# Moving the tiles of one product by 64 bytes, and those behind them by 128

## The chip, the cores and the metric

The kernel runs on the 8 cores of one Trainium2 chip, every core on its own 128 of the 1,024 positions. No core waits for another. The metric is the device time in microseconds of the slowest core.

## The reference, cut to what matters

One residual block in float32: a norm, one wide projection, gated linear attention (branch A) beside sliding-window attention (branch B), gates, an output projection and an MLP.

```
hn = rmsnorm(h, norm_mix);  proj = hn @ w_in        # q|k|v|g|alpha of A, q|k|v of B, two gates
k_to_end = k * exp(total - cum)                      # keys decayed to the end of their chunk
states   = scan(state * exp(decay) + k_to_end^T @ v) # state that each chunk starts from
o        = o_intra + q_dec @ states
merged   = sigmoid(gate_a) * A + sigmoid(gate_b) * B;  h += merged @ w_out
h       += relu(rmsnorm(h) @ w_up)^2 @ w_down
```

A core needs the state from all positions ahead of its own. It does not compute the values of the history: the state is (keys decayed to the end)^T @ (history @ w_v), taken as G @ w_v with G = history^T @ keys, a 1,024 x 512 matrix. G is the product that the change is about.

## The kernel before

**Products.** Each float32 factor is split in a high part and a remainder, both of type float32r, and a product is three matmuls: high by high, high by low, low by high (`three`, lines 1035 to 1037). The first operand of a matmul stands still in TensorE (it is loaded by a weight load, PEld in the profile), the second streams through. In a row of the trace the streaming tile stands first and the stationary one behind it: `ps<-w_hi,gt_hi` has gt_hi loaded and w_hi streaming.

**Weights.** They come as 148 pieces of 128 x 1,024 numbers (512 KB, 4,096 bytes for each partition; 8 of the pieces are history). SyncE issues all their transfers in one order (line 488) into 29 homes: `w_raw` (6), `w_gates` (3), `w_gt` (8) and `w_more` (12), each free once VectorE has read what was there. ScalarE copies a piece into one of 5 slots of `w_hi` (line 512), VectorE writes the remainder to `w_lo` (line 750), TensorE streams both. The table `STEPS` sets one order of steps for all engines.

**G and its readers.** Steps ("G", 0) to ("G", 7) make G, a block of 128 rows each, in PSUM. ScalarE writes the high part to `gt_hi` (line 675), VectorE the remainder to `gt_lo` (line 927), 16,384 bytes of each partition for either. Four V pieces then read G: in each, after 6 matmuls of 512 columns for the own values, 24 matmuls of 256 columns have a 128 x 128 block of `gt_hi` or `gt_lo` stationary, 96 in all. After the last of them the space becomes `w_gt`, which holds later weight pieces.

**Layout.** SBUF is laid out by hand: tiles are stacked in the order of the calls of `sb`, and tiles that live at different times share space, each stack in a region of its own behind a tile that only holds room (`hold_...`). In the built kernel nearly every large tile starts on a multiple of 2,048 bytes of its partition: w_raw at 18,432, w_hi at 43,008, w_lo at 63,488, gt_hi and w_gt at 106,496, w_gates at 153,600, w_more at 178,176. Blocks within tiles are 512 bytes or a multiple of it. Of the operands of TensorE two tiles lie otherwise, at 128 past a multiple of 512: `k_end0` (16,512), whose transposes are line 1208, and `ones` (17,536), the stationary operand of line 1074.

Of the kernel before, what the change touches and what calls it, by code (L numbers as in the profile page):

```python
# [20 lines left out]
F32 = mybir.dt.float32  # L21
# [7 lines left out]
P = 128  # L29
# [3 lines left out]
KB = D_MODEL // P  # L33
# [4 lines left out]
GLA_HEADS, DK, DV, RANK = 4, 128, 256, 16  # L38
# [59 lines left out]
PIECE = 1024  # L98
# [11 lines left out]
RAWS_GT, RAWS_MORE = 8, 12  # L110
# [3 lines left out]

OUT_PARTS = [slice(0, HALF), slice(HALF, HALF + HALF // 2), slice(HALF + HALF // 2, D_MODEL)]
WARM = 14
K_WITH_LOW = 5
SQUARES_BEFORE = 3

# [94 lines left out]
def program(nc, xt, xh, x_own, consts, wt, wga, wa2, params, out):  # L214
    with ExitStack() as ctx:
        def sb(name, shape, dt=F32, stack=ctx):
            return stack.enter_context(nc.sbuf_tensor(name, shape, dt))
# [28 lines left out]
        with ExitStack() as region:  # L246
            xg = [sb("xg_hi", [P, KB, SEQ], F32R, region), sb("xg_lo", [P, KB, SEQ], F32R, region)]
        with ExitStack() as region:
            gt = [sb("gt_hi", [P, KB, GLA_HEADS * DK], F32R, region),
                  sb("gt_lo", [P, KB, GLA_HEADS * DK], F32R, region)]  # L250
            qT_hi = sb("qT_hi", [P, KB, P], F32R, region)
            kT_hi = sb("kT_hi", [P, 2, 2 * P], F32R, region)
            act_s = [sb("act_s_hi", [P, KB, P], F32R, region), sb("act_s_lo", [P, KB, P], F32R, region)]
            silu = sb("silu", [P, GLA_HEADS * DV], F32, region)
            gate_a = sb("gate_a", [P, D_MODEL], F32, region)
            o_tok = sb("o_tok", [P, GLA_HEADS, DV], F32, region)
            gate_b = sb("gate_b", [P, D_MODEL], F32, region)
        with ExitStack() as region:
            sb("hold_gates", [P, 2 * KB * GLA_HEADS * DK + KB * P + 2 * 2 * P + 2 * KB * P], F32, region)
            w_gates = sb("w_gates", [P, 3, PIECE], F32, region)  # L260
        with ExitStack() as region:
            sb("hold_gt_q", [P, 2 * KB * GLA_HEADS * DK + KB * P + 2 * 2 * P], F32, region)
            qT_lo = sb("qT_lo", [P, KB, P], F32R, region)
            kT_lo = sb("kT_lo", [P, 2, 2 * P], F32R, region)
        with ExitStack() as region:
            w_gt = sb("w_gt", [P, RAWS_GT, PIECE], F32, region)
            merged = sb("merged", [P, D_MODEL], F32, region)
            sb("hold_kT", [P, 2 * 2 * P], F32, region)
            act_m = [sb("act_m_hi", [P, KB, P], F32R, region), sb("act_m_lo", [P, KB, P], F32R, region)]
            x_res = sb("x_res", [P, D_MODEL], F32, region)  # L270
            act_h = [sb("act_h_hi", [P, KB, P], F32R, region), sb("act_h_lo", [P, KB, P], F32R, region)]
            h1 = sb("h1", [P, D_MODEL], F32, region)
        with ExitStack() as region:
            sb("hold_gt", [P, RAWS_GT, PIECE], F32, region)
            out_tok = sb("out_tok", [P, D_MODEL], F32, region)
            sb("hold_kT2", [P, 2 * 2 * P], F32, region)
            act_u = [sb("act_u_hi", [P, 2, 4, P], F32R, region), sb("act_u_lo", [P, 2, 4, P], F32R, region)]
            u_tok = sb("u_tok", [P, 2, HALF], F32, region)
# [117 lines left out]
        def wait_lo(eng, m):  # L396
            eng.wait_ge(lo_done, m + 1)
# [632 lines left out]
        def _(pe):  # L1030
# [53 lines left out]
            pe.wait_ge(const_set, 2)  # L1084
            for _ in range(WARM):
                t_.matmul(ps[:, 7, 0:P], ones[:], ones[:], start=True, stop=True)
            pe.wait_ge(wa_lo, 1)
            def k_block(h, g, k):
                c = slice(g * HALF, (g + 1) * HALF)
                return three(ps[:, k_banks(h) + g, :], weights(FIRST[("K", h)], k, P), (xg[0][:, k, c], xg[1][:, k, c]),  # L1090
                             k == 0, k == KB - 1)

            def first_block(k):

                w = weights(0, k, P)
                o = [ps[:, k_banks(0) + g, :] for g in range(2)]
                x = [[xg[part][:, k, g * HALF:(g + 1) * HALF] for g in range(2)] for part in range(2)]
                pe.wait_ge(w0_hi, 1)
                for g in range(2):
                    t_.matmul(o[g], w[0], x[0][g], start=k == 0, stop=False)  # L1100
                for g in range(2):
                    t_.matmul(o[g], w[0], x[1][g], start=False, stop=False)
                pe.wait_ge(w0_lo, 1)
                for g in range(2):
                    t_.matmul(o[g], w[1], x[0][g], start=False, stop=False)

            for k in range(KB):
                low_rank(k)
                if k < HALVED:
                    first_block(k)  # L1110
                elif k < K_WITH_LOW:
                    wait_lo(pe, 0)
                    for g in range(2):
                        k_block(0, g, k)
            for k in range(K_WITH_LOW, KB):
                for g in range(2):
# [327 lines left out]
```

## Time and profile before

| | |
|---|---|
| median of 3 runs | 345.45 us (345.37 to 346.18) |
| profiled execution | 345.37 us, of which the slowest core's span is 343.6 us |
| spans of the 8 cores | 342.2 to 343.6 us |
| granted TensorE clock | 0.999 to 1.0 of full speed on every core |
| busy: PE, weight loads, DVE, ACT | 337.6, 273.2, 279.0, 247.0 us |
| DMA | 83.21 MB, mean 242 GB/s |

PE is TensorE's matmuls, PEld its weight loads, DVE VectorE, ACT ScalarE, SP SyncE. The profile is of one execution on its slowest core, core 6. A matmul's recorded duration covers its way through the pipeline, so that durations of neighbours overlap; how fast matmuls follow each other is read from their starts.

### The profile page before, as it was taken

To read this page: it belongs to the slowest core of one execution; us is meant where nothing else is said; L and a number is where in the kernel's file an instruction comes from. 1 tells how busy PE (TensorE), PEld (TensorE's weight loads), DVE (VectorE), ACT (ScalarE), POOL (GpSimd) and SP (SyncE) were. 2 spreads that over 40 slices of the span, in tenths; PEclk is the share of its full clock that TensorE was granted. 3 is DMA by queue.
4 is the path that set the end of the run, shared out by engine and by line. 5 is a ranking of instruction groups with operands and counts; after the bars stand their busy time and mean duration, and the time that the engine had idled before them with its cause. 6 is when DMAs were issued, how large, how long until landed. Compare 5 with 4: busy or idle time off the path is not lost.

```text
span 343.6 us, 4440 instructions; the slowest of 8 cores (342.2 to 343.6 us)
## 1 busy us (share of the span) xinstructions
PE 337.6 (98%) x1624; PEld 273.2 (80%) x1624; DVE 279.0 (81%) x337; ACT 247.0 (72%) x335; POOL 1.0 (0%) x7
## 2 busy tenths in 40 slices
PE   8899999999999999999999999999999999999996
PEld 7577788888788888888887568787788888888885
DVE  2699699868986574558589966989999989998894
ACT  4796779757965454632959688877889888888880
POOL 0000000000000000000000000000000000000000
PEclk9999999999999999999999999999999999999999
DMA  7999433350998846659549999999999999999701
GB/s 188 296 282 259 147 122 126 122 171 17 274 319 282 249 157 197 178 186 292 191 125 284 325 340 327 341 324 326 318 332 332 336 286 340 336 328 320 249 2 61
DMA packets 23781, 83.21 MB, mean 242 GB/s; under 512 B 2768, under 2 KB 3152, under 8 KB 23760
## 3 DMA queue, kind: packets, MB, share of 16 engines
q1 hardware_dynamic: 22896, 81.47, 74.9%
q10 hardware_dynamic: 864, 1.46, 1.3%
q8 instruction: 13, 0.21, 0.3%
q14 instruction: 8, 0.07, 0.1%
HBM read 82.40 MB, written 0.52 MB: 241 GB/s over the span
## 4 chain that ended last, share of the span: by engine, by line
PE 86%; DVE 6%; DMA 3%; ACT 2%; issue 1%; SPq 1%; DVEq 0%
PE ps L1035 26%; PE ps L1037 25%; PE ps L1036 25%; DMA w_raw<-xt 3%; DVE w_lo L750 2%; PE ps L1314 1%; PE ps L1304 1%; PE ps L1337 1%; ACT xg_hi L536 1%; PE ps L1181 1%; PE ps L1285 1%; PE ps L1282 1%; PE ps L1138 1%; DVE t_e L833 1%; PE ps L1065 1%
## 5 line engine op out<-in xcount | busy, mean ns | idle before, releaser
L750 DVE TENSOR_TENSOR w_lo<-w_raw,w_hi 128x1024 fp32r<-128x1024 f32 (+1 forms) x63 | 73.7, 1207 | 7.0 <-ACT w_hi L512 7.0
L512 ACT ACTIVATE w_hi<-w_raw 128x1024 fp32r<-128x1024 f32 (+1 forms) x63 | 64.7, 1044 | 16.7 <-PE ps L1037 16.6
L512 ACT ACTIVATE w_hi<-w_more 128x1024 fp32r<-128x1024 f32 x41 | 43.0, 1059 | 7.8 <-PE ps L1037 7.6
L750 DVE TENSOR_TENSOR w_lo<-w_more,w_hi 128x1024 fp32r<-128x1024 f32 x41 | 48.5, 1218 | 0.1
L750 DVE TENSOR_TENSOR w_lo<-w_gt,w_hi 128x1024 fp32r<-128x1024 f32 x32 | 37.9, 1218 | 2.4 <-ACT w_hi L512 2.4
L1035 PE MATMUL ps<-w_hi,xo_hi 128*128 128x512 f32 x96 | 38.7, 403 | 0.0
L512 ACT ACTIVATE w_hi<-w_gt 128x1024 fp32r<-128x1024 f32 x32 | 33.4, 1060 | 6.1 <-PE ps L1037 5.9
L1036 PE MATMUL ps<-w_lo,xo_hi 128*128 128x512 f32 x96 | 37.5, 391 | 0.0
L1037 PE MATMUL ps<-w_hi,xo_lo 128*128 128x512 f32 x96 | 37.5, 390 | 0.0
L1035 PE MATMUL ps<-w_hi,act_h_hi 128*128 128x512 f32 x64 | 25.9, 405 | 0.0
L1035 PE MATMUL ps<-w_hi,act_u_hi 128*128 128x512 f32 (+1 forms) x68 | 25.8, 380 | 0.0
L1036 PE MATMUL ps<-w_lo,act_u_hi 128*128 128x512 f32 (+1 forms) x68 | 25.6, 377 | 0.0
L1037 PE MATMUL ps<-w_hi,act_u_lo 128*128 128x512 f32 (+1 forms) x68 | 25.6, 377 | 0.0
L1037 PE MATMUL ps<-w_hi,act_h_lo 128*128 128x512 f32 x64 | 25.1, 391 | 0.0
L1036 PE MATMUL ps<-w_lo,act_h_hi 128*128 128x512 f32 x64 | 25.0, 390 | 0.0
L1035 PE MATMUL ps<-xg_hi,w_hi 128*128 128x512 f32 x60 | 23.9, 398 | 0.0
L1037 PE MATMUL ps<-xg_hi,w_lo 128*128 128x512 f32 x60 | 23.4, 390 | 0.0
L1036 PE MATMUL ps<-xg_lo,w_hi 128*128 128x512 f32 x60 | 23.4, 389 | 0.0
L1035 PE MATMUL ps<-kend,w_hi 128*128 128x512 f32 x56 | 22.1, 395 | 0.0
L1037 PE MATMUL ps<-kend,w_lo 128*128 128x512 f32 x56 | 21.8, 390 | 0.0
L1036 PE MATMUL ps<-kend,w_hi 128*128 128x512 f32 x56 | 21.8, 389 | 0.0
L1035 PEld LDWEIGHTS ps<-w_hi,xo_hi 128*128 128x128 f32 x96 | 18.0, 188 | 4.6 <-issue 0.7
(225 smaller groups left out, 681.5 us busy)
## 6 DMA issues: line engine op xcount, KB each, us to landing
w_raw<-wt SPq DMA_DIRECT2D x57, 512.0 KB, 6.5
w_more<-wt SPq DMA_DIRECT2D x41, 512.0 KB, 18.4
w_gt<-wt SPq DMA_DIRECT2D x32, 512.0 KB, 16.5
w_gates<-wt SPq DMA_DIRECT2D x9, 512.0 KB, 4.9
w_raw<-xt SPq DMA_DIRECT2D x8, 512.0 KB, 8.9
w_raw<-xh SPq DMA_DIRECT2D x6, 448.0 KB, 6.3
w_gates<-xh SPq DMA_DIRECT2D x2, 448.0 KB, 8.4
w_raw<-wt SPq DMA_DIRECT2D x2, 256.0 KB, 6.7
```

The lines of the kernel that those rows point to most:

```text
L512: a.activation(w_hi[:, m % SLOTS, 0:size], raw_piece(n, size), ACT.Copy).then_inc(hi_done, 1)
L536: a.activation(xg[0][:, k, c], raw_piece(x_at(k))[:, c], ACT.Copy, scale=cols[:, C_MIX + k:C_MIX + k + 1]).then_inc(x_hi, 1)
L750: v.tensor_tensor(w_lo[:, s, 0:size], raw_piece(w_at(m), size), w_hi[:, s, 0:size].bitcast(F32), ALU.subtract).then_inc(lo_done, 1)
L833: v.tensor_tensor_scan(e[:, P + 1:], t_b[:, P:SEQ - 1], t_a[:, P:SEQ - 1], 0.0, ALU.add, ALU.subtract).then_inc(scanned, 1)
L1035: t_.matmul(o, x[0], w[0], start=start, stop=part, skip_group_check=part)
L1036: t_.matmul(o, x[0], w[1], start=False, stop=part, skip_group_check=part)
L1037: return t_.matmul(o, x[1], w[0], start=False, stop=stop or part, skip_group_check=part)
L1065: ins = t_.matmul(ps[:, g, :], cut, xg[part][:, k, c], start=k == 0 and part == 0, stop=k == KB - 1 and part == 1)
L1138: ins = t_.matmul(ps[:, 4 + g, :], w_a2[:, i * DK:(i + 1) * DK], a_low[:, g * HALF:(g + 1) * HALF], start=True, stop=True)
L1181: ins = t_.transpose(blocks(6 + j // 4)[:, j % 4], t_e[:, i % 2, (j + 1) * P:(j + 2) * P], ident)
L1282: t_.matmul(o, masked[:, h], v_tok[:, h], start=True, stop=False, skip_group_check=True)
L1285: ins = t_.matmul(o[r], q_dec[:, h, r], state[:, c, h], start=False, stop=True, skip_group_check=True)
```

## The change

Ahead of `gt_hi` stands a new tile of 16 numbers (64 bytes), and another one behind `gt_lo`. Both halves of G so start 64 bytes later, at 106,560 and 122,944, and everything stacked behind them in that region 128 bytes later. The other regions that share this space get the same 128 bytes, so that what overlapped before still overlaps and nothing else does: `w_gt` moves from 106,496 to 106,624, `w_gates` from 153,600 to 153,728, and `qT_hi`, `kT_hi`, `qT_lo`, `kT_lo`, `act_s`, `silu`, `gate_a`, `gate_b`, `o_tok`, `merged`, `act_m`, `x_res`, `act_h`, `h1`, `out_tok`, `act_u` and `u_tok` by 128 bytes as well. `w_raw`, `w_hi`, `w_lo`, `xo`, `xg`, `kend`, `w_more` and all else stay. Nothing reads or writes the new tiles. On every engine the instructions, their shapes, their order and what they wait for are the same as before; only addresses differ.

```diff
+GT_OFF = 16
...
         with ExitStack() as region:
+            sb("gt_off", [P, GT_OFF], F32, region)
             gt = [sb("gt_hi", [P, KB, GLA_HEADS * DK], F32R, region),
                   sb("gt_lo", [P, KB, GLA_HEADS * DK], F32R, region)]
+            sb("gt_end", [P, GT_OFF], F32, region)
             qT_hi = sb("qT_hi", [P, KB, P], F32R, region)
...
         with ExitStack() as region:
-            sb("hold_gates", [P, 2 * KB * GLA_HEADS * DK + KB * P + 2 * 2 * P + 2 * KB * P], F32, region)
+            sb("hold_gates", [P, 2 * GT_OFF + 2 * KB * GLA_HEADS * DK + KB * P + 2 * 2 * P + 2 * KB * P], F32, region)
             w_gates = sb("w_gates", [P, 3, PIECE], F32, region)
         with ExitStack() as region:
-            sb("hold_gt_q", [P, 2 * KB * GLA_HEADS * DK + KB * P + 2 * 2 * P], F32, region)
+            sb("hold_gt_q", [P, 2 * GT_OFF + 2 * KB * GLA_HEADS * DK + KB * P + 2 * 2 * P], F32, region)
...
         with ExitStack() as region:
+            sb("w_gt_off", [P, 2 * GT_OFF], F32, region)
             w_gt = sb("w_gt", [P, RAWS_GT, PIECE], F32, region)
...
         with ExitStack() as region:
-            sb("hold_gt", [P, RAWS_GT, PIECE], F32, region)
+            sb("hold_gt", [P, 2 * GT_OFF + RAWS_GT * PIECE], F32, region)
             out_tok = sb("out_tok", [P, D_MODEL], F32, region)
```

## Rows read from the trace of the kernel before

**Rows 1.** the page: span of the slowest core, busy time of each engine.

```profile
span 343.6 us, 4440 instructions; the slowest of 8 cores (342.2 to 343.6 us)
...
PE 337.6 (98%) x1624; PEld 273.2 (80%) x1624; DVE 279.0 (81%) x337; ACT 247.0 (72%) x335; POOL 1.0 (0%) x7
```

**Rows 2.** the chain that ended last, merged, 230 to 241 us: start, duration, what.

```profile
230.16 0.70 DVE gate_a L985
...
240.30 0.61 DVE act_m_lo L991
```

**Rows 3.** groups by line and shape: engine, operation, tiles, count | busy us, mean ns.

```profile
L1036 PE MATMUL ps<-kend,w_hi 128*128 128x512 f32 x56 | 21.8, 389 | 0.0
L1036 PEld LDWEIGHTS ps<-w_lo,xo_hi 128*128 128x128 f32 x96 | 18.1, 188 | 3.2
...
L1036 PEld LDWEIGHTS ps<-w_lo,gt_hi 128*128 128x128 f32 x32 | 6.1, 190 | 0.3
```

**Rows 4.** timeline of PE, V step: start, duration; twelve spacings from first to last.

```profile
174.68 0.28 PE L1035 MATMUL ps<-w_hi,gt_hi 128*128 128x256 f32 x1
...
176.11 0.40 PE L1035 MATMUL ps<-w_hi,xo_hi 128*128 128x512 f32 x1
```

**Rows 5.** timeline of PE, last product: thirteen spacings from first to last.

```profile
334.57 0.39 PE L1036 MATMUL ps<-w_lo,act_u_hi 128*128 128x512 f32 x1
...
337.51 0.39 PE L1037 MATMUL ps<-w_hi,act_u_lo 128*128 128x512 f32 x1
```

**Rows 6.** the tile k_end0: count, ns min/median/max, first and last start, forms.

```profile
L584 ACT ACTIVATE k_end<-k_end x4: 239/244/250, 51.5 to 84.7; 128x64 f32<-128x64 f32 x4
L847 DVE TENSOR_TENSOR k_end<-k_end,k_raw x4: 216/220/222, 53.6 to 86.6; 128x64 f32<-128x64 f32 x4
L1208 PEld LDWEIGHTS ps<-const,k_end x4: 109/110/112, 131.4 to 131.9; 128*64 128x64 f32 x4
```

**Rows 7.** line 846, the operation of line 847 on k_dec.

```profile
L846 DVE TENSOR_TENSOR k_dec<-k_dec,k_raw x4: 283/284/285, 53.4 to 86.4; 128x128 f32<-128x128 f32 x4
```

**Rows 8.** line 583, the function of line 584 into k_dec.

```profile
L583 ACT ACTIVATE k_dec<-t_e x4: 293/296/307, 51.3 to 84.5; 128x128 f32<-128x128 f32 x4
```

**Rows 9.** line 1074, weight loads of the tile ones.

```profile
L1074 PEld LDWEIGHTS ps<-x_sqs,ones x4: 188/188/192, 33.1 to 34.2; 128*128 128x128 f32 x4
```

**Rows 10.** stages: PE, PEld, DVE, ACT, POOL busy, clock, DMA share, GB/s.

```profile
183.00:230.00 47.00, 47.00 (x229) 34.39 (x228) 39.17 (x60) 38.81 (x63) 0.00 (x0) 1.00 1.00 328
```

**Rows 11.** the tile w_gt, whole span: its reads by ScalarE and VectorE.

```profile
L512 ACT ACTIVATE w_hi<-w_gt x32: 1040/1062/1073, 201.2 to 328.0; 128x1024 fp32r<-128x1024 f32 x32
L750 DVE TENSOR_TENSOR w_lo<-w_gt,w_hi x32: 1214/1218/1226, 202.3 to 330.3; 128x1024 fp32r<-128x1024 f32 x32
```

**Rows 12.** the tile w_gt, its first eight transfers, issued at 176 to 183 us.

```profile
L488 SPq DMA_DIRECT2D w_gt<-wt x8: 430/586/1378, 176.8 to 181.7; - x8
...
DMA to landing us min/median/max: 6.4/10.1/14.8
```

**Rows 13.** the tile w_more, the last transfer of weights.

```profile
L488 SPq DMA_DIRECT2D w_more<-wt x1: 1392/1392/1392, 308.4 to 308.4; - x1
...
DMA to landing us min/median/max: 18.5/18.5/18.5
```

**Rows 14.** timeline of ScalarE, the reader of that transfer.

```profile
333.92 1.06 ACT L512 ACTIVATE w_hi<-w_more 128x1024 fp32r<-128x1024 f32 x1 [0.30 <-PE ps L1037]
```

**Rows 15.** the tile w_gates, its first transfers, issued at 80 to 90 us.

```profile
L488 SPq DMA_DIRECT2D w_gates<-wt x2: 431/433/435, 83.8 to 84.3; - x2
...
DMA to landing us min/median/max: 6.7/8.3/9.8
```

**Rows 16.** timeline of ScalarE, the first reader of w_gates.

```profile
92.30 1.05 ACT L512 ACTIVATE w_hi<-w_gates 128x1024 fp32r<-128x1024 f32 x1
```

**Rows 17.** stores of the output: KB each, us to landing.

```profile
out<-out_tok ACTq DMA_DIRECT2D x1, 256.0 KB, 2.1
...
out<-out_tok SPq DMA_DIRECT2D x1, 128.0 KB, 1.9
```

## The prediction

> **What bounds the kernel now.** I read the page first, for the spans: 343.6 us on the slowest core, with TensorE busy in 337.6 of them [rows 1]. The profiled execution took 345.37 us, so 1.8 us lie around the span, and it stands 0.1 us below the median of 345.45. The reader should see that no wait is left that is worth naming: whatever changes the time must change how fast matmuls follow each other, or make TensorE wait where it does not now. There is one exception. In the chain of waits, VectorE and not TensorE sets the pace from 230.16 to 240.91 us: gate_a, merged, the remainders of weight pieces and act_m_lo, 12 operations one behind the other, of which the first and the last stand in [rows 2]. Some of these tiles are moved.
>
> Next I read the speed of TensorE itself. In the V step, 12 matmuls of 256 columns with blocks of G stationary take from 174.68 to 176.11 us, 1.43 / 12 = 119 ns each [rows 4]. In the last product, 13 spacings of 512 columns take from 334.57 to 337.51 us, 2.94 / 13 = 226 ns each [rows 5]. The clock is granted in full [rows 10]; at 2.4 GHz and a column per cycle 256 and 512 columns are 107 and 213 ns. So about 13 ns go with each matmul on top of its columns, with 256 columns and with 512.
>
> Last, the transfers. From 183 to 230 us the DMA engines are busy all the time, at 328 GB/s [rows 10], and the margins below show that it stays like this to the end. They are not waited for, but they have no time to spare either.
>
> **The change part by part.** No instruction is added, dropped or reordered, so no count changes. What can change is a duration, for each kind of access to a tile that no longer starts on a multiple of 512 bytes. I take the kinds in turn.
>
> Weight loads of G, 64 bytes off. 96 matmuls, all on the path, 119 ns apart. This is the place where a slower load shows first, since it has 119 ns to be hidden in, where the products with 512 columns leave 226. A load is recorded with 188 ns for xo and 190 ns for G [rows 3]; how much of it overlaps the next one is not seen, so that the load may be all that sets the 119 ns. Bounds: if each load showed in full, 96 x (190 - 119) = 6.8 us would be added; below nothing, see the first rival. The nearest rows are the two stationary operands that lie 128 bytes off today. The tile `ones` loads 128 x 128 numbers in 188 ns, the same as on the grid [rows 3, 9], and k_end0 loads 64 columns in 110 ns [rows 6]. They are plain float32 and off by 128, not float32r and off by 64, which is why I keep a range, but they are the nearest and I take 0.
>
> Weight loads of the moved act_s, act_m, act_h and act_u, 128 bytes off. By the steps of the kernel they are 48 + 48 + 192 + 204 = 492 loads. They are the same distance off as `ones`, and all but 24 have a spacing of 226 ns around them, 107 ns more than the G matmuls manage with. So a load could take 107 ns more than G's before it shows. I take 0.
>
> Streaming operands. w_hi and w_lo, which nearly all products stream, stay where they are. Only kT in the small score products moves, 24 matmuls. 0.
>
> ScalarE and VectorE on moved tiles. k_end0 lies 128 bytes off and has 64 elements for each partition; the same operations on the grid are k_dec's with 128 [rows 7, 8] and those on weight pieces with 1,024 [rows 11]. VectorE: (1,218 - 284) / 896 = 1.04 ns for an element, so 64 elements on the grid would take 284 - 64 x 1.04 = 217 ns, and k_end0 takes 220 [rows 6]. ScalarE: (1,062 - 296) / 896 = 0.855, so 296 - 55 = 241 ns, and k_end0 takes 244 [rows 6]. Off the grid costs 3 ns at most, which may as well be the fit. On the 12 operations in the stretch where VectorE is the path 3 ns each are 0.04 us; I take 0, and bound it at 0.1.
>
> Transfers into w_gt (32) and w_gates (11), x_res, and out of out_tok. No row shows a transfer to an address off the grid. Costs here have cover. The last weight transfer of the kernel is issued at 308.4 us and lands 18.5 us later, at 326.9 [rows 13]; ScalarE reads it at 333.92 [rows 14]: 7.0 us to spare. The first w_gt transfers are issued at 176.8 and land after 6.4 us, at 183.2 [rows 12], and the first read is at 201.2 [rows 11]: 18 us to spare. The margin shrinks from 18 to 7 us while the queue is full, so a slower transfer comes off the margin in full. A piece is 524,288 bytes, at 328 GB/s 1.60 us; 32 of them are 51 us, and they may get 7.0 / 51 = 14% slower before anyone waits. The tightest place is the first w_gates piece: issued at 83.8, landed after 6.7 us at 90.5 [rows 15], read at 92.30 [rows 16]: 1.8 us, or 27% of its 6.7. The last store stands on the path with 1.9 us for 128 KB; a store of twice the bytes takes 2.1 [rows 17], so I bound what it can lose at 0.2 us. For the rest I take 0.
>
> The DMA engines are full in these rows, and a page has a rule that speaks against the change. In the Trainium skill, DMA: Bandwidth & Descriptors, section How a descriptor splits into AXI transactions, a descriptor is cut at 256-byte boundaries, and one that starts off such a boundary has a first transaction that begins at the boundary below, with the bytes ahead fetched for nothing. By that rule a run of 4,096 bytes that starts 128 bytes off would take 132 beats where it takes 128, 3.1% more, which I estimate at 51 x 0.031 = 1.6 us over all w_gt pieces. By the row the sum adds 0 for this, and by the rule 0 as well, since 1.6 us are less than the 7.0 of margin; only the last store would grow by a few hundredths.
>
> Sum: 343.6 + 0 + 1.8 = **345.4 us**.
>
> **The rivals.** *Faster: two reads of SBUF collide today.* Everything that TensorE reads starts on the same 512-byte grid, and each matmul has 13 ns more than its columns need. If that is a clash of the load with the stream at equal addresses within such a block, a stationary tile that is 64 or 128 bytes off would be rid of it: 96 x 12 = 1.2 us for G, and 492 x 13 = 6.4 us for the act tiles, together 7.6 and 337.8 us; with G alone 344.2. For it speaks only that no float32r product of this kernel has its operands off the grid, so that the trace cannot exclude it. Against it speaks that the extra is alike in all groups, kend, whose blocks stream in four runs that lie 7,168 bytes apart, among them (389 ns mean against 389 to 391 for the others) [rows 3]: a clash that depends on address would show some spread. Chance 0.07.
>
> *Slower: loads of G off the grid take longer.* The place is the four V pieces between 151 and 176 us. It decides from the point where a load no longer fits in 119 ns; beyond it each ns costs 96 ns. A load 10 ns longer gives 346.4, and in full 6.8 us, 352.2. For it: at 119 ns it has the least cover in the kernel, and the 64 bytes are a distance that no row shows. Against it: `ones`, at 188 ns. Chance 0.08.
>
> *Slower: the full queue.* The place is the last four pieces, at 329 to 334 us. It decides at 14% on each w_gt transfer. At 25%, 51 x 0.25 - 7.0 = 5.8 us, 351.2 us. For it: the DMA share of 1.00. Against it: 14% would be a large price for 128 bytes in 4,096. Chance 0.05.
>
> *The change does nothing*, for which my forecast stands: 345.4 us, its own range 344.8 to 346.2. Chance 0.80.
>
> **How the numbers follow.** 0.3% of 345.45 is 1.0 us, about what a measurement can tell from no change. Faster 0.07 (the first rival); slower 0.13 (the two others); same 0.80. The time is that of the likeliest case, 345.4. The range runs from 344.4 to 347.0: below, to G's part of the gain; above, to loads of G that are 16 ns longer. What is left out is most of the first rival and the larger half of the other two, 0.05 and 0.08 or so.
>
> **What the profile would show.** Right: spacings of 119 ns in the V step and 226 ns in the last product, weight loads of 188 and 190 ns, a share of TensorE of 337.6 us, the DMA engines full at 328 GB/s, some 7 us between the last landing and its reader. First rival: spacings below 115 or 220 ns. Second: spacings above 125 ns in the V step, with loads recorded above 190 ns. Third: w_gt transfers that take longer to land and a ScalarE that waits for a DMA after 300 us. I would be wrong in the step on loads if G's spacing moves at all, and in the step on VectorE if the chain from 230 to 241 us gets longer.

## The result and the profile after

| | before | changed |
|---|---|---|
| median of 7 runs | 346.18 us | 347.14 us |
| profiled execution, slowest core's span | 345.37 us, 343.6 us | 347.18 us, 345.4 us |

The ratio is **1.0037, with a 95% interval of 1.002 to 1.0054**: slower by some 1.3 us. The forecast was no change, at 345.4 us in a range of 344.4 to 347.0. The median lies 0.14 us above that range, and the interval excludes no change. One execution of the changed kernel and two of before took over 364 us; the ratio leaves such executions out, and without it the median of the changed kernel is 346.9 us, just inside the range. The medians of the kernel before lie between 345.7 and 346.6 us in the series below, so totals are compared by ratios within one series.

The page of the changed kernel, its slowest core being core 1:

```profile
span 345.4 us, 4440 instructions; the slowest of 8 cores (343.9 to 345.4 us)
...
PE 339.1 (98%) x1624; PEld 272.3 (79%) x1624; DVE 279.2 (81%) x337; ACT 247.2 (72%) x335; POOL 1.0 (0%) x7
```

The span of core 6 and the medians of the two dies (each line: span, granted clock):

```profile
core 6: 343.9 us, clock 1.000
...
die 0 (median of its cores): 344.9 us, clock 1.000
die 1 (median of its cores): 344.2 us, clock 1.000
```

TensorE is busy 1.5 us longer than in [rows 1] with the same 1,624 matmul records. The medians of the dies rise from 343.2 and 343.1 us to 344.9 and 344.2 at the same clock, so the loss is on both dies; in the last stage of the table below every core loses between 1.7 and 2.0 us. Core 6, shown before, is read again so that like stands beside like. First its timeline of PE in the V step; a row is start, duration, engine, line, tiles:

```profile
170.47 0.28 PE L1039 MATMUL ps<-w_hi,gt_hi 128*128 128x256 f32 x1
...
171.84 0.40 PE L1039 MATMUL ps<-w_hi,xo_hi 128*128 128x512 f32 x1
...
173.23 0.28 PE L1039 MATMUL ps<-w_hi,gt_hi 128*128 128x256 f32 x1
...
174.64 0.40 PE L1039 MATMUL ps<-w_hi,xo_hi 128*128 128x512 f32 x1
```

These are two stretches of 12 matmuls on G: 1.37 / 12 = 114 ns each in the first, 1.41 / 12 = 117.5 ns in the second. [Rows 4] had 119. The same core in the last product, 13 spacings as in [rows 5]:

```profile
334.40 0.40 PE L1041 MATMUL ps<-w_hi,act_u_lo 128*128 128x512 f32 x1
...
337.44 0.39 PE L1039 MATMUL ps<-w_hi,act_u_hi 128*128 128x512 f32 x1
```

That is 3.04 / 13 = 234 ns, where [rows 5] had 226. The groups by line and shape (count | busy us, mean ns of one) show the loss too. The first line is from before, the others from the changed kernel:

```profile
L1036 PE MATMUL ps<-w_lo,act_u_hi 128*128 128x512 f32 x60 | 23.4, 389 | 0.0
```

```profile
L1041 PE MATMUL ps<-w_hi,xo_lo 128*128 128x512 f32 x96 | 37.5, 391 | 0.0
...
L1040 PE MATMUL ps<-w_lo,act_u_hi 128*128 128x512 f32 x60 | 23.7, 395 | 0.0
...
L1040 PEld LDWEIGHTS ps<-w_lo,gt_hi 128*128 128x128 f32 x32 | 6.1, 189 | 0.3
```

The products on xo, whose tiles did not move, have 390 and 391 ns before and after, and those on act_u go from 389, the mean that kend has in [rows 3] too, to 395. The weight loads of G are recorded with 189 ns where [rows 3] had 190, those of act_u with 188 before and after. So both halves of the change act, in opposite directions, and the records of the loads do not follow the spacings.

Starts of all matmuls on all 8 cores tell where in the kernel the time goes. The table is worked out from the traces: each stage runs from the first matmul of one product to the first of another, in us, as a mean of the 8 cores; "to the end" is to the start of the last matmul.

| trace | first products, to G | making G | V pieces (they read G) | from act_s to the end |
|---|---|---|---|---|
| before | 89.96 | 60.12 | 58.87 | 130.00 |
| changed | 89.98 | 60.11 | 58.57 | 131.85 |
| G 64 alone | 90.26 | 60.12 | 58.61 | 129.99 |
| behind 128 | 90.13 | 60.11 | 58.87 | 131.84 |
| behind 64 | 90.16 | 60.11 | 58.90 | 131.92 |
| acts 128 | 90.27 | 60.11 | 58.84 | 131.77 |
| transfers 128 | 90.05 | 60.12 | 58.87 | 130.01 |
| stream 64 | 91.02 | 61.44 | 59.10 | 130.17 |

The changed kernel gains 0.30 us where G is read and loses 1.85 us behind it. The first stage, in which the start waits for transfers, differs by up to 0.6 us between executions of kernels in which no operand of its matmuls was moved (89.92 us in the tenth experiment below, 90.49 in the ninth); it is noise in every total below. The last stage differs by 0.03 us at most between the traces that have all act tiles at a multiple of 256 bytes and the streaming tiles unmoved.

### The profile page after: what moved, and what is told of

The parts are those of the page before. It is cut to its first block, busy times and chain, and to the rows that moved or that the text cites. A ratio compares the mean times of both kernels' runs of the same rounds, so it can differ in the third digit from the quotient of the medians.

```text
span 345.4 us, 4440 instructions; the slowest of 8 cores (343.9 to 345.4 us)
## 1 busy us (share of the span) xinstructions
PE 339.1 (98%) x1624; PEld 272.3 (79%) x1624; DVE 279.2 (81%) x337; ACT 247.2 (72%) x335; POOL 1.0 (0%) x7
## 4 chain that ended last, share of the span: by engine, by line
PE 86%; DVE 6%; DMA 4%; ACT 1%; issue 1%; SPq 1%; DVEq 0%
PE ps L1039 26%; PE ps L1041 25%; PE ps L1040 25%; DMA w_raw<-xt 4%; DVE w_lo L754 2%; PE ps L1318 1%; PE ps L1308 1%; PE ps L1341 1%; PE ps L1185 1%; PE ps L1289 1%; PE ps L1286 1%; ACT xg_hi L540 1%; PE ps L1142 1%; DVE t_e L837 1%; PE ps L1069 1%
```

## The experiments

Distances are meant from the 512-byte grid on which all large tiles start before the change.

**First: only G moves.** The changed kernel with the tiles behind G shifted by a whole 512 bytes:

```diff
+BEHIND = 128
...
-            sb("gt_end", [P, GT_OFF], F32, region)
+            sb("gt_end", [P, BEHIND - GT_OFF], F32, region)
...
-            sb("w_gt_off", [P, 2 * GT_OFF], F32, region)
+            sb("w_gt_off", [P, BEHIND], F32, region)
```

> Edit: as the changed kernel, but all that lies behind G starts 512 bytes later than before instead of 128, so that only the two halves of G are off the 512-byte grid (by 64). Theory A (a stationary tile's own start within 512 bytes sets how fast matmuls with it follow each other: 64 bytes help G's 256 columns, 128 bytes hurt the 512 columns of the act tiles): matmuls on G 117 ns apart instead of 119 to 120, those on act tiles back at 227 ns, total 0.3 us below before, about 345.1. Theory B (the transfers into w_gt and w_gates, 128 bytes off, cost the time): they are on the grid again, so the total is at before as well, but the act tiles keep their 232 ns. Theory C (nothing but a difference of two executions): act tiles at 227 or 232 ns by chance and G unchanged.

Measured: ratio to before 0.9972 (0.9945 to 0.9999). Its core 6 in the last product, 13 spacings:

```profile
333.36 0.39 PE L1041 MATMUL ps<-w_lo,act_u_hi 128*128 128x512 f32 x1
...
336.30 0.39 PE L1042 MATMUL ps<-w_hi,act_u_lo 128*128 128x512 f32 x1
```

2.94 / 13 = 226 ns: the act tiles are back. The expectation had G's matmuls 117 ns apart, and over all cores they are 116. By the table G's stage keeps its gain, 58.61, and the last stage is at 129.99. So the gain belongs to G and the loss to what lies behind it. That speaks for theory A. Theory B is not separated from it here, since the targets of the transfers are back on the grid too; the fifth experiment asks for it alone.

**Second: only the tiles behind move, by 128.**

```diff
-            sb("gt_off", [P, GT_OFF], F32, region)
...
-            sb("gt_end", [P, GT_OFF], F32, region)
+            sb("gt_end", [P, 2 * GT_OFF], F32, region)
```

> Edit: as the changed kernel, but G stays where it was before; only the tiles behind it are 128 bytes off. Theory A: G's matmuls 119 to 120 ns apart as before, act tiles 232 ns, 468 matmuls of 512 columns x 4.5 ns = 2.1 us more than before, 347.5, and 0.3 us more than the changed kernel. Theory B: the same transfers are off as in the changed kernel, so the same 347.1 with transfers that land later, and no dependence on G. Theory C: within 0.3% of before.

Measured: ratio 1.0042 (1.0013 to 1.0071). G's stage is back at 58.87 and the last stage at 131.84, 1.84 us above before. As theory A has it, though the 2.1 us that it took from 468 spacings is 0.3 us high: the first matmul of a step, which waits for another engine, hides part of it.

**Third: the tiles behind by 64.** As the second, with `GT_OFF` in place of `2 * GT_OFF` everywhere.

> Edit: G stays; the tiles behind it, w_gt and w_gates among them, are off by 64 bytes instead of 128. Theory A1 (64 bytes help and 128 hurt, whatever the number of columns): act tiles 224 to 225 ns apart, 468 x 2.5 ns = 1.2 us less than before, 344.3. Theory A2 (any start off the grid hurts where 512 columns stream, and G gained by something that belongs to 256 columns): act tiles 229 to 232 ns apart, 1 to 2 us more than before, 346.5 to 347.5. Theory B: transfers 64 bytes off cost as much as 128 off, 347.1.

Measured: ratio 1.0064 (1.0032 to 1.0096). Theory A1 falls, and A2 is right in direction; its 229 to 232 ns for the act tiles were a little low. Core 6 in the last product, 13 spacings of 512 columns and then 23 of 256:

```profile
335.77 0.39 PE L1039 MATMUL ps<-w_lo,act_u_hi 128*128 128x512 f32 x1
...
338.80 0.40 PE L1040 MATMUL ps<-w_hi,act_u_lo 128*128 128x512 f32 x1
339.03 0.28 PE L1038 MATMUL ps<-w_hi,act_u_hi 128*128 128x256 f32 x1
...
341.64 0.28 PE L1040 MATMUL ps<-w_hi,act_u_lo 128*128 128x256 f32 x1
```

3.03 / 13 = 233 ns, 7 more than on the grid, but (341.64 - 339.03) / 23 = 113.5 ns, 6 less than the 120 that the same 24 matmuls on act_u take before. So the same tile, at the same 64 bytes, is slower under 512 streamed columns and faster under 256: what sets G apart from the act tiles is the number of columns.

**Fourth and seventh: a distance for each tile.** In these, the fifth, the sixth and the eighth every tile group of the region has a hole of its own in front, so that each can be set by itself. The lines of the fourth, with offsets in elements of 4 bytes; the seventh has G at 192 bytes, act_s at 16, act_m at 96, act_h at 448 and act_u at 256:

```diff
+        AT_G, AT_Q, AT_A, AT_S, AT_H, AT_E = 0, 8320, 9856, 12032, 13056, 15232
...
+            put(AT_A + 8, "act_s", region)
+            put(AT_A + 64, "act_m", region)
+            put(AT_H + 48, "act_h", region)
+            put(AT_A + 96, "act_u", region)
```

> Edit: each stationary tile at a distance of its own from the grid: G 128 bytes, act_s 32, act_m 256, act_h 192, act_u 384; all else on the grid. Theory A with a period of 128 bytes or less: act_m, act_u and G as on the grid or as at 128. Theory A with the 512-byte grid: the spacing of 512 columns depends on the distance, 32 and 64 below or at 227 ns, 128 and more above, act_h and act_u above 230 ns; G at 128 bytes 122 to 124 ns, not 117. Total within 343.5 to 349.

> Edit: each stationary tile at a distance of its own again: G 192 bytes, act_s 16, act_m 96, act_h 448, act_u 256; all else on the grid. If the pattern repeats with 256 bytes (act_m at 256 was at 227): act_u 227 ns, act_h as at 192, which was 226 to 232 with a mean of 229. If it repeats with 64 bytes only in the mean: act_h 233. If 16 bytes already cost: act_s above 229. G at 192: between 113 and 121 ns; a value below 116 for all would be better than the changed kernel. Total within 345 to 348.

Measured: ratios 1.0024 (0.9993 to 1.0055) and 0.9997 (0.9973 to 1.0022). The spacing of each group, in ns, as a mean over all cores (start to next start within one tile, without spacings over 1.15 of the median, which are the ends of steps). On the grid the mean of G lies between 118.7 and 119.8 in different kernels, so differences of 1 ns in its row say little:

| tile, columns | grid | other distances |
|---|---|---|
| act_s, 512 | 228.4 | 16: 233.0, 32: 233.0, 64: 233.3, 128: 232.3 |
| act_m, 512 | 229.9 | 64: 233.0, 96: 233.6, 128: 232.8, 256: 230.1 |
| act_h, 512 | 228.6 | 64: 233.2, 128: 232.9, 192: 229.5, 448: 229.6 |
| act_u, 512 | 227.2 | 64: 233.3, 128: 233.2, 256: 227.5, 384: 232.3 |
| act_u, 256 | 119.7 | 64: 113.6, 128: 118.9, 256: 119.7, 384: 118.8 |
| G, 256 | 119.1 | 64: 116.1, 128: 120.2, 192: 117.6, 320: 116.0 |

Already 16 bytes cost the full 5 ns. At 256 bytes everything is as on the grid, and 384 is like 128 within 1 ns, 448 like 192, 320 like 64: the pattern repeats with 256 bytes. The 512-byte grid of the fourth expectation is wrong: it had 32 bytes at or below 227 ns, act_h at 192 above 230 and G at 128 between 122 and 124, and they came at 233.0, 229.5 and 120.2. The total of the fourth cannot be told from no change, though its last stage is 1.2 us longer: only the traces separate this case.

**Fifth: only the targets of transfers move.** w_gt and w_gates 128 bytes off, all else on the grid.

> Edit: all tiles on the 512-byte grid except w_gt and w_gates, the targets of 43 transfers, which are 128 bytes off. Theory B (transfers off the grid cost the time): 347.1 or more, last piece landing later. Theory A (stationary tiles): no difference from before, 345.4 to 346.2 in the same units; all products of 512 columns 227 ns apart, G 120.

Measured: ratio 0.9996 (0.9982 to 1.001), and no stage of the table differs. The view of w_gt on core 6 (count: ns min/median/max of the issues, first and last start, and below from issue to landing):

```profile
L518 SPq DMA_DIRECT2D w_gt<-wt x32: 327/490/3489, 176.0 to 299.2; - x32
...
DMA to landing us min/median/max: 5.8/14.8/20.4
```

The median landing is 14.8 us after the issue, where the same view of before has 16.5 on the same core; the longest is 20.4 us, against 20.1. Nothing waits for it. Theory B falls: 43 transfers to addresses 128 bytes off cost nothing that can be measured.

**Eighth: only the stationary act tiles move.** act_s, act_m, act_h and act_u by 128 (with qT_lo and kT_lo in the space of act_s).

> Edit: only the stationary tiles act_s, act_m, act_h and act_u (and qT_lo and kT_lo, which share their space) are 128 bytes off; transfers, G and all tiles that ScalarE and VectorE alone use are on the grid. Theory A: act tiles 232 ns apart and the whole 2 us of the tiles behind, ratio 1.005 to 1.006. Theory B: no difference from before.

Measured: ratio 1.0063 (1.0042 to 1.0084); last stage 131.77. That is 1.77 of the 1.84 us of the second experiment. Tiles that only ScalarE and VectorE use, and transfers, have at most 0.07 us left between them in this stage.

**Sixth: the streaming tiles move too.** w_hi and w_lo 64 bytes off, G and the act tiles as well; xo, xg and kend stay.

```diff
+        sb("w_off", [P, 16])
         w_hi = sb("w_hi", [P, SLOTS, PIECE], F32R)
         w_lo = sb("w_lo", [P, SLOTS, PIECE], F32R)
+        sb("xo_off", [P, 112])
```

> Edit: w_hi and w_lo, which stream against G, xo and the act tiles, are 64 bytes off, and so are G and the act tiles; xo, xg and kend stay on the grid. Theory A-own (the stationary tile's own start counts): act tiles 233 ns, G 113 and 118 ns in turns as with 64 bytes before, xo 227 ns, but the products with w_hi stationary (xg and kend streaming) 233 ns; total 349 to 350. Theory A-pair (the distance between the stationary and the streaming start counts): act tiles back at 227 ns and G at 120 ns since both are moved alike; xo 229 to 236 ns and xg and kend 233 ns, since only one of the pair is moved; total 347.5 to 349.

Measured: ratio 1.0069 (1.0046 to 1.0091). Core 6 in the last product, act_u and w both at 64, 13 spacings:

```profile
335.52 0.39 PE L1068 MATMUL ps<-w_lo,act_u_hi 128*128 128x512 f32 x1
...
338.47 0.39 PE L1069 MATMUL ps<-w_hi,act_u_lo 128*128 128x512 f32 x1
```

2.95 / 13 = 227 ns: the act tiles are back at the speed of the grid although they are 64 bytes off it. Now a K product of the same trace, where w_hi is stationary at 64 and xg streams on the grid, and the same product before:

```profile
58.10 0.40 PE L1067 MATMUL ps<-xg_hi,w_hi 128*128 128x512 f32 x1
...
59.97 0.40 PE L1069 MATMUL ps<-xg_hi,w_lo 128*128 128x512 f32 x1
```

```profile
58.16 0.39 PE L1036 MATMUL ps<-xg_lo,w_hi 128*128 128x512 f32 x1
...
60.43 0.39 PE L1037 MATMUL ps<-xg_hi,w_lo 128*128 128x512 f32 x1
```

That is 1.87 / 8 = 234 ns against 2.27 / 10 = 227. The loads of kend, which did not move either, are recorded with the same 188 ns in both (ns min/median/max, first and last start), here and then before, but the last of the 56 starts 1.2 us later after the first:

```profile
L1068 PEld LDWEIGHTS ps<-kend,w_hi x56: 187/188/192, 91.4 to 149.6; 128*128 128x128 f32 x56
```

```profile
L1036 PEld LDWEIGHTS ps<-kend,w_hi x56: 187/188/192, 91.5 to 148.5; 128*128 128x128 f32 x56
```

Means of all cores: act_s 228.2, act_m 230.3, act_h 229.1, act_u 227.4 and G 119.8, all within 0.7 of the grid; the products that stream xg and kend 233.3 instead of 227.3 and 227.4; xo, with its own start on the grid and the stream at 64, 230.4 instead of 228.7. Theory A-pair is borne out in every group; where A-own says something else, it is wrong. The loss has moved with it: the last stage is 0.17 us above before, and the making of G, which streams kend, 1.3 us. What counts is the distance between the start of the stationary tile and that of the streaming one. For xo it is -64 bytes, which is 192 modulo 256; its 1.7 ns above the grid are near the 0.9 that act_h has at 192, but not the same.

**Ninth and tenth: is 256 the period?** The first experiment with `BEHIND = 64` (256 bytes), and with `GT_OFF = 80` (320 bytes).

> Edit: G 64 bytes off as in the changed kernel, all that lies behind it 256 bytes off instead of 128. If only the distance between stationary and streaming start within 256 bytes counts, this is the first experiment again: act tiles 227 to 229 ns apart as before the change, G 116 ns, ratio to before 0.996 to 1.000, and the version that beats both. If 256 bytes cost anything, act tiles above 230 ns and the ratio above 1.003. No difference in kind is expected from the transfers into w_gt, now 256 bytes off.

> Edit: G 320 bytes off (256 + 64), all behind it 512 bytes off. By the same theory G's matmuls are 116 ns apart, 113 and 118 ns in turns, as at 64 bytes; if 512 bytes are the period for them, between 117 and 121 ns. All act tiles at 227 to 229 ns.

Measured: the ninth has ratio 1.0003 (0.998 to 1.0027), act_u at 227.2 ns, G at 115.9 ns, V pieces 58.61 and last stage 129.99 us. The tenth, a single execution, has G at 116.0 ns and 58.62 us. Both traces are as expected. The total of the ninth does not show the gain, and could not: its interval reaches 0.2% to either side. With G alone off the grid the V pieces are 0.25 to 0.26 us shorter in three traces (first, ninth and tenth), 0.08% of the time, and 0.30 in the changed kernel; what separates these two lies in matmuls on xo, which did not move. The first experiment's 0.9972 is more than this can give and holds luck; a version that beats the kernel before by anything that its total can show was not found. G alone does beat the changed kernel in the last stage of its trace, by the 1.85 us of the act tiles.

## Why the prediction was wrong

**The step that failed** is "Weight loads of the moved act_s, act_m, act_h and act_u, 128 bytes off ... I take 0". They cost 1.77 us (last stage of the eighth experiment). The step beside it, the loads of G at 0, missed as well, by 0.3 us to the other side, and it was named as the place where a miss would show. Two arguments carried the first, and both were wrong in kind.

*The cover.* The prediction held that a load has 226 ns to be hidden in and could take 107 ns more before it shows. The loads are hidden, at 188 ns before and after. But the spacing of the matmuls grows all the same, 227 to 233 ns. So a load whose recorded time fits behind a matmul is not free for that reason alone; it may still slow the stream that hides it. That it is the stream which is held up, and not the hand-over from one matmul to the next, is not shown.

*The nearest rows.* [Rows 6 and 9] compare recorded durations of loads and of copies on other engines. The duration of a load does not carry the effect: 190 before and 189 after for G, whose spacing changed. What was wanted were spacings of float32r matmuls with operands off the grid; there were none, so the right reading was that the trace is silent on each of the 492 loads. Downwards the 13 ns per matmul on top of the columns bound it, 492 x 13 = 6.4 us; upwards no row does. The range had nothing for these loads above. A loss of 0.37% on the 345.45 us from which the forecast started would be 346.7, still inside it, so that the median fell 0.14 us outside is in part chance. The cost of the act tiles, put at nothing, is not.

**The first rival came nearest to the mechanism** and was given 0.07. How fast matmuls follow each other does depend on where their two operands lie, and moving G by 64 bytes gained, 0.30 us where 1.2 was its price. But it took for granted that leaving the grid helps. Leaving it by 64 bytes helps under 256 columns, by 128 it moves them by about 1 ns, and either hurts under 512; the kernel has 468 moved matmuls of 512 columns and 120 of 256. The argument against it, that all groups show the same 13 ns, proved nothing: kend's runs lie 7,168 bytes apart, which is 28 x 256, so that all groups had the same distance, zero, in the only measure that counts. Its "389 to 391 for the others" also left out line 1035, most of whose groups are recorded with 393 to 414 ns.

**The second rival**, slower loads of G, fell: its 119 ns became 116. **The third**, the full queue, fell as well. The changed kernel's w_gt on core 6:

```profile
L492 SPq DMA_DIRECT2D w_gt<-wt x32: 327/430/3771, 175.5 to 296.2; - x32
...
DMA to landing us min/median/max: 5.2/13.6/20.1
```

The median from issue to landing is 13.6 us, not longer than before. The rule of the Trainium skill that was weighed there (DMA: Bandwidth & Descriptors, How a descriptor splits into AXI transactions) stays possible: its 1.6 us would lie in the margin, and the fifth experiment shows only that nothing comes of it. The rule speaks of bytes fetched, and the change moves where these transfers write, so that applying it here was a step of the prediction's own.

**Steps that held.** VectorE in the stretch where it is the path: 228.88 to 239.64 us on core 6 of the changed kernel, 10.76 us, against 10.75 in [rows 2].

```profile
228.88 0.70 DVE gate_a L989
...
239.03 0.61 DVE act_m_lo L995
```

Transfers at 0 (fifth), copies on ScalarE and VectorE at 0 (the last stage of the eighth is 0.07 us shorter than that of the second, and that is all that they and the transfers can have cost there), no change in order or count. For the small score products the prediction counted 24 matmuls that stream kT and left out that their stationary tile, qT, moves as well; the trace has 48, and the stage that holds them, the making of G, is 60.11 us against 60.12, so nothing came of it.

**Shown and not shown.** Shown: the loss sits in the products with a moved act tile, it follows the distance between stationary and streaming start modulo 256 bytes, and at 64 bytes it changes sign with the number of columns. Not shown: what makes it so, why G at 64 bytes runs in stretches of 113 to 114 and of 118 ns while act_u at 64 stays at 113.5, and whether plain float32 products are touched. Of these only transposes of 128 columns were moved: those with u_tok stationary are 108.3 ns apart before, 108.5 in the changed kernel (128 bytes off) and 108.8 in the third experiment (64), where kernels that leave u_tok in its place have 108.3 to 109.2.

The Trainium skill has a sentence on this very point. In TensorE: Matmul & The Clock Gate, Step-by-step: what each phase is for, TensorE is said to have two independent read ports, and then: "Loading the next tile's weights doesn't steal SBUF read bandwidth from the running matmul." The measurements differ from what a reader would take from it: with loads of 188 ns throughout, the running matmuls follow each other 227 or 233 ns apart by where the loaded tile starts relative to the streamed one. The measurement decides. Whether read bandwidth is what they lose, it does not say.

## What to carry to other kernels

In a kernel like this one, bound by float32r matmuls that each load new weights, the start address of a tile is a cost: keep stationary and streaming tiles on a common 256-byte grid where 512 columns stream, and try 64 bytes of distance only where 256 do. When padding is put into a hand-made layout, pad to a full 256 bytes so that nothing behind it changes its distance. To see such an effect, compare spacings of starts within one product, since recorded durations of loads do not move, those of matmuls overlap, and a difference of 0.4% in the total needs many runs.

## What the runs showed of the hardware that was not expected

How fast float32r matmuls with a new stationary tile each follow one another depends on the distance between the starts of the stationary and the streaming tile, modulo 256 bytes. With 512 columns the mean spacing is 227 to 230 ns, by product, at a distance of 0, 233 at 16, 32, 64 and 96, 232 to 233 at 128, and 1 to 2 ns above the grid at 192. With 256 columns it is 119 to 120 at 0, 113 to 118 at 64, 119 to 120 at 128 and 118 at 192.

On the grid act_u has 227.2 ns with 512 columns and 119.7 with 256. The 256 columns between them take 107.5 ns, one cycle of 2.4 GHz each, so the columns alone are 213 and 107 ns. What a matmul takes beyond its columns is then 7 to 14 ns with 256 columns and 14 to 20 with 512, by the address. That the load of the next tile and the stream of the running one are what meets there is the reading that fits, and no run shows it directly.
